# Expert weights fetched two units at a time from reordered host rows, with near scores in half tiles and a first unit ordered by what is split

**Trace summary.** One profiled execution on the slowest core, in us unless ns is written; L12 is line 12 of the kernel. 1 busy time (PEld: TensorE's weight loads), 2 busy tenths in 40 slices (PEclk: granted clock), 3 DMA queues, 4 the chain that ended last, 5 costly groups with the idle time before them and its releaser, 6 DMA issues.

```text
span 1337.2 us, 38310 instructions
## 1 busy us (share of the span) xinstructions
PE 1304.1 (98%) x17582; PEld 915.3 (68%) x17582; DVE 492.9 (37%) x869; ACT 300.4 (22%) x477; POOL 66.6 (5%) x70
## 2 busy tenths in 40 slices
PE   7999999999999999999999999999999999999976
PEld 7999999878888885565565565565556565655543
DVE  6987878875444552102111112102121103012101
ACT  5454454555444450001000001001000001001001
POOL 1511111010000000000000000000000000000000
PEclk9999999999999999999999999999999999999998
DMA  9544454448666569999999999999999999999993
GB/s 356 205 163 154 156 190 163 154 151 299 251 251 220 189 252 368 404 400 414 419 417 419 420 417 419 419 417 419 420 417 419 419 417 419 419 418 419 419 412 142
DMA packets 65702, 442.73 MB, mean 331 GB/s; under 512 B 7856, under 2 KB 9776, under 8 KB 13440
## 3 DMA queue, kind: packets, MB, share of 16 engines
q1 hardware_dynamic: 62592, 434.92, 81.3%
q0 software_dynamic: 2512, 4.76, 1.1%
q10 hardware_dynamic: 432, 0.54, 0.1%
HBM read 437.57 MB, written 2.62 MB: 329 GB/s over the span
## 4 chain that ended last, share of the span: by engine, by line
PE 88%; DMA 5%; SPq 4%; DVE 1%; ACT 1%; issue 1%; ACTq 0%; DVEq 0%
PE bank L1808 50%; PE bank L464 10%; PE bank L466 10%; PE bank L465 10%; SPq L485 4%; DMA raw_more<-in_expert_units 2%; DMA y_raw<-in_expert_units 2%; PE bank L1830 2%; PE bank L1587 1%; PE bank L1569 1%; PE bank L1602 1%; PE bank L1786 1%; DMA qkT<-in_xT 1%; PE bank L1761 1%; PE bank L1577 0%
## 5 line engine op out<-in xcount | busy, mean ns | idle before, releaser
L1290 DVE TENSOR_TENSOR h<-sg,bank 128x256 f32<-128x256 f32 x56 | 23.6, 422 | 635.8 <-ACT sg L835 257.7
L412 DVE TENSOR_TENSOR w_lo<-raw,w_hi 128x2048 fp32r<-128x2048 f32 x70 | 161.1, 2304 | 58.1 <-ACT w_hi L407 58.0
L833 ACT ACTIVATE sg<-bank 128x256 f32<-128x256 f32 x56 | 21.5, 384 | 697.4 <-PE bank L1808 697.4
L407 ACT ACTIVATE w_hi<-raw 128x2048 fp32r<-128x2048 f32 x71 | 135.9, 1914 | 87.6 <-PE bank L466 84.2
L464 PE MATMUL bank<-w_hi,a_hi 128*128 128x256 f32 (+1 forms) x400 | 136.2, 340 | 1.0 <-DVE a_lo L1154 0.5
L466 PE MATMUL bank<-w_hi,a_lo 128*128 128x256 f32 (+1 forms) x400 | 133.7, 334 | 0.0
L465 PE MATMUL bank<-w_lo,a_hi 128*128 128x256 f32 (+1 forms) x400 | 133.6, 334 | 0.0
L1808 PE MATMUL bank<-w_raw,xg 128*32 128x256 f32 x2272 | 128.0, 379 | 0.9 <-DMA w_raw<-in_expert_units 0.9
L464 PE MATMUL bank<-a_hi,w_hi 128*128 128x256 f32 x384 | 111.5, 290 | 9.0 <-DVE w_lo L982 9.0
L465 PE MATMUL bank<-a_lo,w_hi 128*128 128x256 f32 x384 | 109.4, 285 | 0.0
L466 PE MATMUL bank<-a_hi,w_lo 128*128 128x256 f32 x384 | 109.4, 285 | 0.0
(11 more groups left out here) (265 smaller groups left out, 1718.8 us busy)
## 6 DMA issues: line engine op xcount, KB each, us to landing
w_raw<-in_expert_units SPq DMA_DIRECT2D x84, 1024.0 KB, 27.0
raw<-in_units SPq DMA_DIRECT2D x71, 1024.0 KB, 4.8
raw<-in_expert_units SPq DMA_DIRECT2D x60, 1024.0 KB, 26.6
raw_more<-in_expert_units SPq DMA_DIRECT2D x45, 1024.0 KB, 27.4
raw_late<-in_expert_units SPq DMA_DIRECT2D x45, 1024.0 KB, 27.4
extra<-in_expert_units SPq DMA_DIRECT2D x30, 1024.0 KB, 27.7
a_raw<-in_expert_units SPq DMA_DIRECT2D x28, 1024.0 KB, 27.2
aside_raw<-in_expert_units SPq DMA_DIRECT2D x15, 1024.0 KB, 27.5
```

Of the source, the lines that this page charges most:

```text
L407: nc.scalar.activation(w_hi[:, u % SPLIT, :], where, ACT.Copy).then_inc(hi_ready, 1)
L412: nc.vector.tensor_tensor(w_lo[:, u % SPLIT, :], home(u)[0], w_hi[:, u % SPLIT, :].bitcast(F32), ALU.subtract).then_inc(lo_ready, 1)
L833: last = nc.scalar.activation(sg[:, 0:2 * STRIP].rearrange("p (g c) -> p g c", g=2), gates, ACT.Silu)
L1290: last = nc.vector.tensor_tensor(h[:, 0:2 * STRIP].rearrange("p (g c) -> p g c", g=2), sg[:, 0:2 * STRIP].rearrange("p (g c) -> p g c", g= ...
```

**Timings so far.**

- three runs, us: 1340.68, 1341.10, 1342.05 (median 1341.1)
- the profiled execution, us: 1338.97
- its span, us: 1337.2
- mean granted TensorE clock: 0.995
- TensorE matmul busy: 1304.1 us, 98%
- VectorE busy: 492.9 us, 37%
- ScalarE busy: 300.4 us, 22%
- moved by DMA: 442.73 MB in 65702 packets, mean 331 GB/s
- chain that ended last: PE 88%, DMA 5%, SPq 4%

**Reference program.**

```python
def dilated_attention_mixer(h, w_qkv, w_o, cos, sin):      # layer 0, 3 groups: (window, dilation) (128,1) (512,4) (2048,16)
    qkv = (h @ w_qkv).astype(jnp.float32).reshape(B, S, N_GROUPS, 3, N_HEADS, HEAD_DIM)
    for g in range(N_GROUPS):
        q = apply_rope(qkv[:, :, g, 0], cos, sin) * (HEAD_DIM ** -0.5)
        k = apply_rope(qkv[:, :, g, 1], cos, sin)
        o, lse = dilated_window_attention(q, k, v, DILATIONS[g], WINDOWS[g] // DILATIONS[g])
    ...
def swiglu(h, w_gate, w_up, w_down):
    return (jax.nn.silu(h @ w_gate) * (h @ w_up)) @ w_down
...
def moe_swiglu(h, w_router, w_gate, w_up, w_down):          # layer 1: 8 experts of width 3584, 2 per token
    top_val, top_idx = lax.top_k(logits, TOP_K)
    gates = jax.nn.softmax(top_val, axis=-1)
    ...
    y = swiglu(hf[tok], w_gate[e], w_up[e], w_down[e])      # per expert, on the tokens that chose it
    return y * gate[:, None].astype(y.dtype)
```

**Patch.** The loads of the experts' units are listed in `LOADS` as (first unit, count). Ten of the 23 slots begin a pair: units n and n+1 are then fetched by one transfer, whose run in each partition is 16 KB, where a single one has 8 KB. A pair lands under one semaphore and is issued when the later of the two slots is free. The last unit of an expert is never the first of a pair, and the last six units are single. The slot of unit n is n mod 23, and `raw_late` is merged into `raw_more`, so that the slots of a pair are neighbours in SBUF. On the host the order of the expert array goes from [unit, expert, partition, 2048] to [expert, partition, unit x 2048]: the rows of a single unit were one block of 1 MB, and are now 8 KB runs at a stride of 336 KB. The first 23 loads are single, in a new order from the 15th on.

Two smaller edits: the near scores (group 0) are computed in halves of 64 queries, and the first qkv unit goes through its contraction blocks in the outer loop with the two column pairs inside, where each pair went through all blocks before.

```diff
@@ -82,19 +82,31 @@
-N_FIRST = 22
-SLOT_OF = list(range(N_FIRST))
-FREED = [None] * N_FIRST
-_free = list(range(N_FIRST))
-for _n in range(N_FIRST, MAIN):
-    if _n == N_FIRST:
-        SLOT_OF.append(N_FIRST)
-        FREED.append(None)
-    else:
-        _from = _free.pop(0)
-        SLOT_OF.append(SLOT_OF[_from])
-        FREED.append(_from)
-    _free.append(_n)
+N_FIRST = 23
+N_RING = 23
+PAIRS = (0, 2, 4, 7, 10, 12, 14, 16, 18, 20)
+LATE_ORDER = (15, 14, 17, 21, 16, 18, 19, 20, 22)
+SINGLES_AT_END = 6
+
+
+def load_order():
+
+    order = [(_n, 1) for _n in range(14)] + [(_n, 1) for _n in LATE_ORDER]
+    _n = N_FIRST
+    while _n < MAIN:
+        paired = _n % N_RING in PAIRS and _n % UE != UE - 1 and _n < MAIN - SINGLES_AT_END
+        order.append((_n, 2 if paired else 1))
+        _n += order[-1][1]
+    return order
+
+
+LOADS = load_order()
+LANDED = {}
+LANDINGS = [0] * N_RING
+for _n, _count in LOADS:
+    LANDINGS[_n % N_RING] += 1
+    for _m in range(_n, _n + _count):
+        LANDED[_m] = (_n % N_RING, LANDINGS[_n % N_RING])
@@ -104,11 +116,6 @@
     return 2 * (kind == "up") + half
-
-
-def uses_before(n):
-
-    return SLOT_OF[:n].count(SLOT_OF[n])
@@ -262,8 +269,7 @@
-        raw_more = sb("raw_more", [P, 3, UNIT])
-        raw_late = sb("raw_late", [P, 3, UNIT])
+        raw_more = sb("raw_more", [P, 6, UNIT])
         y_raw = sb("y_raw", [P, UNIT])
@@ -317,7 +323,7 @@
         raw_landed = [sem(f"raw_landed{n}") for n in range(RAW)]
-        ring_landed = [sem(f"ring_landed{n}") for n in range(N_FIRST + 1)]
+        ring_landed = [sem(f"ring_landed{n}") for n in range(N_RING)]
         hi_ready, lo_ready, unit_used = sem("hi_ready"), sem("lo_ready"), sem("unit_used")
@@ -371,18 +377,22 @@
-            return expert_units[j, bass.ds(e, 1)].rearrange("a p (k n) -> (a p) k n", k=2)
-
-        ring = [extra[:, n, :] for n in range(2)]
-        ring += [raw_more[:, n, :] for n in range(3)]
-        ring.append(aside_raw[:, :])
-        ring += [raw_late[:, n, :] for n in range(3)]
-        ring.append(y_raw[:, :])
-        ring += [raw[:, (U_MOE + n) % RAW, :] for n in range(RAW)]
-        ring += [w_raw[:, n, :] for n in (SPLIT, 2, SPLIT + 2, 1, SPLIT + 1)]
-        ring += [a_raw[:, n, :] for n in range(2)]
-        ring.append(w_raw[:, 0, :])
+            return expert_units[bass.ds(e, 1), :, j * UNIT:(j + 1) * UNIT].rearrange("a p (k n) -> (a p) k n", k=2)
+
+        def two_sources(j, e):
+
+            return expert_units[bass.ds(e, 1), :, j * UNIT:(j + 2) * UNIT].rearrange("a p n -> (a p) n")
+
+        places = [(extra, 0), (extra, 1), (raw_more, 0), (raw_more, 1), (raw_more, 2), (raw_more, 3), (aside_raw, None),
+                  (raw_more, 4), (raw_more, 5), (y_raw, None), (raw, 2), (raw, 3), (raw, 0), (raw, 1), (w_raw, 2), (w_raw, 3),
+                  (w_raw, 4), (w_raw, 5), (a_raw, 0), (a_raw, 1), (w_raw, 0), (w_raw, 1)]
+        ring = [tile[:, :] if n is None else tile[:, n, :] for tile, n in places]
         ring.append(hn[:, :, :].rearrange("p t d -> p (t d)"))
+
+        def both_slots(slot):
+
+            tile, n = places[slot]
+            return tile[:, n:n + 2, :].rearrange("p a n -> p (a n)")
@@ -392,10 +402,10 @@
                 n = i * UE + j
-                slot, landings = SLOT_OF[n], uses_before(n) + 1
-            else:
-                slot = j % AGAIN
-                landings = SLOT_OF.count(slot) + UE // AGAIN * (i - E) + j // AGAIN + 1
+                signal, landings = LANDED[n]
+                return ring[n % N_RING], ring_landed[signal], landings * 16
+            slot = j % AGAIN
+            landings = LANDINGS[slot] + UE // AGAIN * (i - E) + j // AGAIN + 1
             return ring[slot], ring_landed[slot], landings * 16
@@ -524,14 +534,14 @@
-            released = {14: (unit_used, U_POOL),
-                        15: (tr_ready, 8),
-                        17: (unit_used, U_POOL + 1),
-                        21: (logits_ready, 1),
-                        N_FIRST: (rows_stored, 16)}
+            released = {15: (unit_used, U_POOL),
+                        14: (tr_ready, 8),
+                        21: (unit_used, U_POOL + 1),
+                        20: (logits_ready, 1),
+                        22: (rows_stored, 16)}
             released.update({10 + n: (lo_ready, U_MOE - RAW + n + 1) for n in range(RAW)})
             e = 0
-            for n in range(len(ahead), MAIN):
+            for n, count in LOADS[len(ahead):]:
                 i, j = divmod(n, UE)
@@ -539,9 +549,13 @@
                     sp.wait_ge(*released[n])
-                elif FREED[n] is not None:
-                    sp.wait_ge(unit_used, U_MOE + FREED[n] + 1)
-                load(expert_source(j, e), expert_home(i, j))
+                elif n >= N_FIRST:
+                    sp.wait_ge(unit_used, U_MOE + n + count - 1 - N_RING + 1)
+                if count == 2:
+                    _where, landed, _value = expert_home(i, j)
+                    sp.dma_start(both_slots(n % N_RING), two_sources(j, e)).then_inc(landed, 16)
+                else:
+                    load(expert_source(j, e), expert_home(i, j))
@@ -1520,18 +1534,30 @@
                     for k in range(KD):
-                        if u == 0 and pair == 0 and k % 2 == 0:
-                            pe.wait_ge(a_lo_ready, k + 2)
-                            if k < 6:
-                                pe.wait_ge(head_lo_ready, k // 2 + 1)
-                            else:
-                                pe.wait_ge(lo_ready, 1)
                         if u == 1 and pair == 0 and k == 4:
...
                                        k == 0, k == KD - 1)
+                last.then_inc(unit_used, 1)
+
+            def first_unit(bank):
+
+                for q in range(4):
+                    pe.wait_ge(a_lo_ready, 2 * q + 2)
+                    if q < 3:
+                        pe.wait_ge(head_lo_ready, q + 1)
+                    else:
+                        pe.wait_ge(lo_ready, 1)
+                    for pair in range(2):
+                        into = bank[:, pair * SEQ:(pair + 1) * SEQ]
+                        for k in (2 * q, 2 * q + 1):
+                            hi, lo = halves(0, k * QW + pair * P, P)
+                            c = slice(k * SEQ, (k + 1) * SEQ)
+                            nc.tensor.matmul(into, hi, a_hi[:, c], start=k == 0 and pair == 0, stop=False, skip_group_check=True)
+                            nc.tensor.matmul(into, hi, a_lo[:, c], start=False, stop=False, skip_group_check=True)
+                            last = nc.tensor.matmul(into, lo, a_hi[:, c], start=False, stop=k == KD - 1, skip_group_check=True)
                 last.then_inc(unit_used, 1)
@@ -1547,6 +1573,8 @@
                         full_unit(n, unit_bank(n))
+                    elif n == 0:
+                        first_unit(unit_bank(n))
                     else:
@@ -1564,10 +1592,12 @@
                         pe.wait_ge(masked_ready, 2 * n)
-                    for side in range(2):
-                        part = slice(side * HD, (side + 1) * HD)
-                        nc.tensor.matmul(ps[3 + side][:, 0:SEQ], qkT[part, c % 2, 0, 0, pair, t * P:(t + 1) * P],
-                                         qkT[part, c % 2, 1, 0, pair, :], start=True, stop=True)
+                    for half in range(2):
+                        own = slice(t * P + half * CLASS, t * P + (half + 1) * CLASS)
+                        for side in range(2):
+                            part = slice(side * HD, (side + 1) * HD)
+                            nc.tensor.matmul(ps[3 + side][half * CLASS:(half + 1) * CLASS, 0:SEQ], qkT[part, c % 2, 0, 0, pair, own],
+                                             qkT[part, c % 2, 1, 0, pair, :], start=True, stop=True)
                     for g in (1, 2):
@@ -1996,18 +2026,18 @@
             units[u] = arrays["pool_w"][0].reshape(KD, P, D // PG).transpose(1, 0, 2).reshape(P, UNIT)
-    expert_units = np.empty((UE, E, P, UNIT), np.float32)
+    expert_units = np.empty((E, P, UE, UNIT), np.float32)
     for j, (kind, b, half) in enumerate(MOE_SEQ):
...
                 rows = arrays["moe_w_down"][0, e, b * EB:(b + 1) * EB].reshape(STRIPS, STRIPS, SLOTS, D)[:, 2 * half:2 * half + 2]
-                expert_units[j, e] = rows.transpose(0, 2, 1, 3).reshape(P, UNIT)
+                expert_units[e, :, j] = rows.transpose(0, 2, 1, 3).reshape(P, UNIT)
             else:
...
                         for name in ("gate", "up")]
-                expert_units[j, e] = np.stack(both, axis=3).reshape(P, UNIT)
-    return units, expert_units
+                expert_units[e, :, j] = np.stack(both, axis=3).reshape(P, UNIT)
+    return units, expert_units.reshape(E, P, UE * UNIT)
```

**Effect.** The edit saved 0.6% of the run time.

The kernel after takes 1332.7 us in the median (1332.66 to 1334.47, four runs), the kernel before 1340.9 us (1340.36 to 1342.05, four runs): a ratio of 0.994 with a 95% interval of 0.9928 to 0.9952, some 8.2 us. The profiled execution took 1332.74 us, its span is 1330.9 us.

A forecast was written before the change was run, and what follows sets the result against it. Transfers and TensorE together were taken to hold the experts' stage, with only TensorE's idle time recoverable. 1341.1 - 8 (experts) - 1.3 (first unit) = 1331.8 us, 8 in 10 between 1326 and 1342.

The forecast's parts named there:

- TensorE and the transfers both bound the stage, and only TensorE's idle time can be had back: Experts' stage: transfers at 418 GB/s and TensorE both hold it; faster transfers return only TensorE's idle time, together 10.0 us.
- The rate rises by 1.5%, the transfers gain 12 us, and of the 10 us that TensorE idles 8 come back: Experts' loads: 16 KB runs raise the rate an estimated 1.5%; transfers gain 12 us, 8 of 10 us idle return.
- The rate is that of all engines together: Experts' transfers: unstated assumption; 418 GB/s in every window was taken to give 2.51 us a unit.
- The first unit gives 1.3 us, as TensorE has work for its two gaps of 0.43 and 1.85 us: First qkv unit: the second column pair inside fills both gaps, unless the next unit waits for its split; 1.3 us.
- The near scores keep their columns in flight and give nothing: Near scores in the first part: their columns stay in flight, so the edit was given nothing.
- A shift of the first part reaches the end: First part to the end: unstated assumption; the first unit's 1.3 us was subtracted in full beside the experts' 8.
- The strongest way to the other side, rows at a stride of 336 KB are slower: Experts' loads: rate 1.5% lower, last unit 12 us later, 1352 us; slower by over 0.2% had chance 0.14.

The follow-up runs named there:

- E335: Not a run: the last of the 336 expert units in the order of their use; the stage ends with its use.
- E68: Not a run: an expert unit, counted in the order of use; a single unit in the kernel after.
- E329: Not a run: an expert unit, counted in the order of use; first unit of the last pair of the kernel after.
- E330: Not a run: an expert unit, counted in the order of use; second unit of the last pair of the kernel after.
- E72: Not a run: the expert unit at which the measured step between landings begins.
- E268: Not a run: the expert unit at which the measured step between landings ends.
- run 613: Not a run of the kernel: a 16 KB run of a transfer, which took an engine 613 ns in the median.

**Why the prediction came out near the time, and which of its steps missed.**

In this part E0 to E335 are the 336 expert units in the order of their use, "the ring" is the 23 slots that they are loaded into, and "the stage" runs from the use of E0 to that of E335. A transfer lands in 16 parts, one on each DMA engine.

The main cause of the gain is the cheaper transfer: with runs of 16 KB the DMA engines move 424 GB/s instead of 418 in a stage that is tied to the transfers, and that is worth 5.0 us net of the kernel's 8.2 us. With every load single on the same host rows the rate fell back to 418 GB/s, the stage from the first to the last expert unit took 816.2 us instead of 810.4, and the kernel 1336.4 us instead of 1332.7. The second cause, 2.9 us, is the near scores in half tiles, to which the prediction gave nothing. It said 1331.8 us and the kernel took 1332.7. That it came so near is in part luck: three of its terms were off, to both sides.

**TensorE and the transfers both bound the stage, and only TensorE's idle time can be had back.** Right. The idle time that could be had was put at 10.0 us; the waits for transfers were 10.6 us.

**The rate rises by 1.5%, the transfers gain 12 us, and of the 10 us that TensorE idles 8 come back.** Right in mechanism, and nearly so in the rate; the size of the term was off, 5.0 us instead of 8. In the mean of all bytes 8 KB cost an engine 309.8 ns instead of 314.9, 1.6% less, and the weights came at 417.9 GB/s instead of 412.5, 1.3% more. But TensorE waits for the last landing of a transfer, and the step from one last landing to the next fell by 1.1%, from 2.576 to 2.547 us. Over some 285 units (E50 to the end) that is an estimated 8.3 us. Two costs of the pairs come off. The first lies early in the stage, where the ring is full: with single loads up to the 69th expert unit the stage was 1.3 us shorter, and E68 landed 127.0 us after the use of E0 instead of 128.5. That a pair waits for the later of its two slots, and the engines run short meanwhile, is the likely reason; no run separates it from others. The second lies at the end, where TensorE is at the heels of the transfers and must wait for both units of a pair: with 17 single units at the end instead of five (the last pair of the kernel after is E329 and E330) the stage was 1.05 us shorter, although the last unit landed no sooner (806.2 us after the use of E0 in both). 8.3 - 1.3 - 1.05 leaves 6.0 us, and 5.8 us is what the pairs gave against the same kernel with single loads; each of these terms is from one trace. Against the kernel before it was 5.0 us, as the stage of the kernel with single loads from the new rows was 0.8 us longer than that of the kernel before. The transfers stayed the limit: they never gained the 12 us that would have outgrown the idle time, and 7.8 us of waits are left.

**The rate is that of all engines together.** This was assumed without a word, and it hid a part. A unit can be used when the last of its 16 landings is in, and the landings drift apart. In the kernel before, those of the unit E48 lie within 2.1 us, those of E312 within 18.7 us, in two groups of eight: from E72 to E268 the first landing moved on by 2.507 us a unit, the last by 2.576. TensorE waits for the slow eight, whose step is 2.8% longer. The end shows it, in two windows of 10 us of the kernel after; the last two numbers are the DMA share and GB/s.

```profile
1280.00:1290.00 10.00, 6.90 (x122) 4.14 (x122) 0.00 (x0) 0.00 (x0) 0.00 (x0) 1.00 1.00 422
1300.00:1310.00 10.00, 10.00 (x120) 5.38 (x114) 0.86 (x2) 0.38 (x1) 0.00 (x0) 1.00 0.50 209
```

The share of 0.50 fits the landings: half of the engines are done while the other half works on. The pairs did not mend that: at E312 the landings were 19.9 us apart.

**The first unit gives 1.3 us, as TensorE has work for its two gaps of 0.43 and 1.85 us.** Wrong. The rows after:

```profile
14.96 0.28 PE L1560 MATMUL bank<-a_hi,w_lo 128*128 128x256 f32 x1
15.53 0.39 PE L474 MATMUL bank<-a_hi,w_hi 128*128 128x256 f32 x1 [0.29 <-DVE w_lo L1006]
...
22.70 0.39 PE L474 MATMUL bank<-w_hi,a_hi 128*128 128x256 f32 x1 [0.71 <-DVE w_lo L1006]
```

The gaps inside the first unit are gone and it ends 2.2 us earlier, but TensorE then waits for the splitting of the next units (0.29 and 0.71 us, none of which stood there before). By the tenth unit of the first part the lead over the kernel before is 0.2 us, and with the old order of the first unit put back it is 0.3: the new order gives nothing. The prediction had named this way out ("unless the next unit then waits for its own split") and still counted 1.3 us.

**The near scores keep their columns in flight and give nothing.** Wrong. What stands between the near matmuls and the smaller ones behind them changed. TensorE (PE) and its weight loads (PEld) in one scores step, before:

```profile
132.82 0.70 PE L1569 MATMUL bank<-qkT 64*128 64x256 f32 x4
133.45 0.32 PEld L1577 LDWEIGHTS bank<-qkT 64*64 64x64 f32 x16 [0.33 <-issue]
133.45 0.46 PE L1577 MATMUL bank<-qkT 64*64 64x64 f32 x16
...
133.84 0.39 PE L464 MATMUL bank<-a_hi,w_hi 128*128 128x256 f32 x1
```

and after:

```profile
131.82 0.66 PE L1599 MATMUL bank<-qkT 64*64 64x256 f32 x8
...
132.09 0.49 PEld L1607 LDWEIGHTS bank<-qkT 64*64 64x64 f32 x16
132.31 0.41 PE L1607 MATMUL bank<-qkT 64*64 64x64 f32 x16
...
132.65 0.38 PE L474 MATMUL bank<-a_hi,w_hi 128*128 128x256 f32 x1
```

Before, the weights of the 64x64 tiles are loaded only as the 64x128 matmuls end, after 0.33 us in which the load unit idled. After, the load begins at 132.09, 0.22 us ahead of the first matmul that uses it and while the near ones still run. The idle time stands in all 16 scores steps of the kernel before, and in none of the kernel after:

```profile
L1577 PEld LDWEIGHTS bank<-qkT x256: 129/134/135, 70.3 to 271.9; 64*64 64x64 f32 x128
...
  issue: 5.3, 16
```

Here the step takes 0.83 us instead of 1.02, and all 16 together take 13.2 us instead of 16.4. The Trainium skill, page "TensorEngine Tiling (Array Packing)", section "Key Properties", says that a change of the tiling mode drains the engine and that different tiles can load weights and multiply in parallel. The trace agrees: the load runs beside the matmuls where the shape stays the same and not where it changes, and the step with the change is 0.19 us longer. With this edit alone in the kernel before, the stretch from the 10th to the 43rd unit shrank by 2.9 us and the kernel took 1337.4 us instead of 1340.1 (the runs of before on the same chip).

**A shift of the first part reaches the end.** The prediction counted on it silently, by adding the first unit's gain to that of the experts. It holds, fully or nearly. With the near scores put back into whole tiles the experts began 1.5 us later than in the kernel after, and the last unit was used 1.5 us later. When in the kernel before the near scores alone were changed, the experts began 3.3 us earlier and 2.8 us were left at the last unit.

**The strongest way to the other side, rows at a stride of 336 KB are slower.** It did not happen: with single loads from the new rows a run of 8 KB took 314.9 ns in the mean, as before. The stage of that kernel was 0.8 us longer than before. But it was also 0.45 us longer in the kernel before with only its near scores changed, which keeps the old rows and slots. So the 0.8 us are an upper bound, from one trace, for the new rows and the new order of the slots together; which of the two costs something, or neither, stays open.

So errors cancelled in part: the experts' stage gave 5.0 us instead of 8, and the first part gave 3.1 instead of 1.3, from the near scores instead of the first unit.

**What to carry to other kernels.**

In a stage where both the transfers and TensorE are near their limit, judge a faster transfer by the slowest DMA engines: measure the step from one last landing to the next, and not the rate of all engines together. Joining transfers had a cost at two places here, where the buffers were full (1.3 us) and where the consumer waited for each landing (1.05 us), so try single ones there. Try the same tile shape for small matmuls that follow each other. Before a gap is filled, ask whether the work behind it has its input ready.

**What the runs showed of the hardware that was not expected.**

- In the experts' stage the landings of one transfer on its 16 DMA engines drift apart by up to 20 us over 700 us of full load, in two groups of eight (a load of the kernel before: six between 1224.0 and 1224.9 us, two at 1227.0 and 1228.3, eight between 1240.4 and 1242.6). It was the same in all eight traces. What slows the eight was not tried.
- An 8 KB run took an engine 312 ns in the median and a 16 KB run 613 ns, so that by an estimate some 11 ns of a run do not depend on its length (2 x 312 - 613). The rate of 424 GB/s is near the ceiling of 435 GB/s that the Trainium skill names in "DMA: Bandwidth & Descriptors", section "Where 436 GB/s comes from", and far above the 358 GB/s of HBM for a core that the same section takes as the limit of such loads, as half of a stack's 716 GB/s. Here one core ran, and the measurement decides.
- Behind the last expert unit the same code took 13.1 us in one trace and 14.1 to 15.0 us in seven others; the reason was not looked for.
